# First expert layer: rows collected under the quarter tiles, quarters kept on chip; feed-forwards: two turns of hidden rows moved

## The edit

Expert layer. `y_slots` loses the two quarter tiles; the stores, their fill and the condition on them go. Rows that lie in a quarter get share 0 in the gathered sum (`base_share`). The gathers wait for the 16 full tiles only and write to a buffer that takes the place of the weight parts. For the quarters, TensorE turns one-hot rows into slots by token (`turn_slots`) and multiplies the weighted quarter output, in high and low parts, with them (`project`); VectorE adds that to the residual (`add_quads`). TensorE's order interleaves slots and back turns with the quarter halves; the last full tile's down pieces move ahead by two halves. The norm of all four token tiles is made at once behind that. The filler at the end falls from 24 to 16.

Feed-forwards. The first block's gate and up sums use two of the accumulators' banks; its hidden rows are turned after the first piece of block 1, those of the last block after the first of the two down pieces before its own, into the buffers of the inputs.

```diff
@@ experts
-        self.y_slots = nc.dram_tensor("y_slots", (18 * P, D), F32, kind="Internal").ap()
+        self.y_slots = nc.dram_tensor("y_slots", (16 * P, D), F32, kind="Internal").ap()
+            late = self.sb(ctx, "collected_rows", [P, 2 * nt, D])
+            PB = (0, 1, 6, 7, 4, 5, 2, 3)
...
                     for m in range(2, len(HALVES)):
+                        if m == 4:
+                            store(NFULL - 1)
                         sp.wait_ge(s["quad_used"], SETS.rindex(SETS[m], 0, m) + 1)
                         for q in range(4):
                             quad_refill(m, q)
-                        if m == 4:
-                            store(NFULL - 1)
-                    store(NTILE - 2)
-                    store(NTILE - 1)
...
-                    pool.wait_ge(s["stored0"], 16 * (NTILE // 2))
-                    pool.wait_ge(s["stored1"], 16 * (NTILE // 2 - 1))
-                    pool.wait_ge(s["stored_last"], 16)
+                    pool.wait_ge(s["stored0"], 16 * (NFULL // 2))
+                    pool.wait_ge(s["stored1"], 16 * (NFULL // 2))
+                    pool.wait_ge(s["used"], NPIECE)
...
                         if half == 0 and kind == "D":
                             pe.wait_ge(s["hh_done"], i + 1)
-                            pe.wait_ge(s["y_done"], 2 * i)
+                            if i == NFULL:
+                                pe.wait_ge(s["y_done"], 2 * NFULL)
+                            else:
+                                pe.wait_ge(s["quad_lo"], 2)
...
+                    def turn_slots(w):
+                        pe.wait_ge(s["slots_made"], 2 * w + 2)
...
+                        for t in range(nt):
+                            for v in range(2):
+                                nc.tensor.matmul(ps[:, RB, t * P:(t + 1) * P], onehot[:, 2 * t + v, :], self.c("ident"),
+                                                 start=(v == 0), stop=(v == 1))
+                        for q in range(2 * nt):
+                            last = nc.tensor.matmul(ps[:, XB, w:w + 1], onehot[:, q, :], share[:, q // 2, q % 2:q % 2 + 1],
+                                                    start=(q == 0), stop=(q == 2 * nt - 1))
+                        last.then_inc(s["slots_turned"], 1)
+
+                    def project(w, k):
...
+                        nc.tensor.matmul(ps[:, bank, :], yh[w][:, cols], token_of[w], start=(w == 0), stop=False)
+                        last = nc.tensor.matmul(ps[:, bank, :], yl[w][:, cols], token_of[w], start=False, stop=(w == NQUAD - 1))
...
-                    for m in range(4):
-                        quad_half(m)
+                    quad_half(0)
+                    quad_half(1)
                     turn_x(NTILE - 1)
                     for n in segment(NFULL):
                         piece(n)
+                    quad_half(2)
+                    quad_half(3)
+                    turn_slots(0)
                     turn_hidden(NTILE - 2)
-                    for m in range(4, 9):
-                        quad_half(m)
+                    quad_half(4)
+                    quad_half(5)
+                    turn_slots(1)
+                    quad_half(6)
+                    back_turn(0)
+                    quad_half(7)
+                    back_turn(1)
+                    quad_half(8)
                     turn_hidden(NTILE - 1)
-                    for m in range(9, 12):
-                        quad_half(m)
-                    back_turn(0)
-                    back_turn(1)
-                    out_totals(0)
...
+                    back_turn(2)
+                    quad_half(9)
+                    back_turn(3)
+                    quad_half(10)
+                    quad_half(11)
+                    for k in range(6):
+                        project(0, k)
+                    for k in range(6):
+                        project(1, k)
+                    for k in range(6, KD):
+                        project(0, k)
+                        project(1, k)
...
-                    self.stay_awake(0, 24)
+                    self.stay_awake(0, 16)
...
+                    def quad_lo(w):
+                        for half in range(2):
...
+                            V.scalar_tensor_tensor(out=yl[w][:, cols], in0=ps[:, DB + half, :], scalar=row_share[:, w:w + 1],
+                                                   in1=yh[w][:, cols].bitcast(F32), op0=ALU.mult, op1=ALU.subtract).then_inc(s["quad_lo"], 1)
+                    def add_quads(k):
+                        dve.wait_ge(s["projected"], k + 1)
+                        for c in range(nb):
...
+                    add(3)
+                    quad_lo(0)
+                    quad_lo(1)
+                    for k in range(KD):
+                        add_quads(k)
...
@@ feed_forward
+        XBANK = (2, 3, 0, 1, 4, 5, 6, 7)
+        def gub(b):
+            return ACC if b == 0 else 0
+            hidden_parts = lambda b: (hh[:], hl[:]) if b < BLOCKS - 1 else (xh[:, 0:2, :], xl[:, 0:2, :])
...
-                            elif j == 0:
+                            elif j == 0 and b >= 2:
                                 pe.wait_ge(s["hid_done"], 2 * b)
...
                     for b in range(BLOCKS + 1):
                         for m in segment(b):
                             piece(m)
-                        if b < BLOCKS:
+                            if m == at["GU", 1, 0]:
+                                turn_hidden(0)
+                            if m == at["D", BLOCKS - 2, 0]:
+                                turn_hidden(BLOCKS - 1)
+                        if 0 < b < BLOCKS - 1:
                             turn_hidden(b)
...
-                            if q == 0 and b:
+                            if q == (2 if b == 1 else 0) and b:
                                 hidden_hi(b - 1)
```

More of the change, by code:

```diff
@@ L1614, in experts @@
             quad_hidden = {NFULL + w: a[:].rearrange("p (k t) -> p k t", k=4) for w, a in enumerate((sparts, part))}
-            osq, odiag = onehot, part[:].rearrange("p (t n) -> p t n", t=nt)
-            ossq = self.sb(ctx, "out_rstd", [P, nt])
+            odiag = part[:].rearrange("p (t n) -> p t n", t=nt)
+            base_both = self.sb(ctx, "two_base_rows", [P, nt, 2])
+            base_share = self.sb(ctx, "two_base_shares", [P, nt, 2])
+            row_share = self.sb(ctx, "quad_row_shares", [P, NQUAD])
+            with ExitStack() as pieces:
+                wh = self.sb(pieces, "w_hi", [P, SLOTS, 1024], F32R)
+                wl = self.sb(pieces, "w_lo", [P, SLOTS, 1024], F32R)
+            late = self.sb(ctx, "collected_rows", [P, 2 * nt, D])
+            token_of = {w: a[:].rearrange("p k t -> p (k t)") for w, a in enumerate((hh, hl))}
+            yh = [xh[:, w].rearrange("p k t -> p (k t)") for w in range(NQUAD)]
+            yl = [xl[:, w].rearrange("p k t -> p (k t)") for w in range(NQUAD)]
+            PB = (0, 1, 6, 7, 4, 5, 2, 3)
             def back(t, w):
-                return third[:, w, :] if t == 2 else (xt, y)[w][:, t % 3, :]
+                return late[:, 2 * t + w, :]
             stage_rows = [xt[:, 0, :], xt[:, 1, :], y[:, 0, :], y[:, 1, :]]
@@ L1647, in store @@
                         sp.wait_ge(s["y_done"], 2 * i + 2)
[L1648 to L1652, removed]
+                        sp.dma_start(self.y_slots[i * P:(i + 1) * P, :], y[:, i % 2, :]).then_inc(s[f"stored{i % 2}"], 16)
                     def refill(kind, i, j):
@@ L1675, in quad_refill @@
                         sp.dma_start(quad_pair(SETS[m], q), panel, cond=in_use[n]).then_inc(s[f"quad_in_{SETS[m]}"], 16)
-                    for w in range(NQUAD):
-                        sp.dma_start(self.y_slots[(NFULL + w) * P:(NFULL + w + 1) * P, :],
-                                     H[:, 2 * w:2 * w + 2, :].rearrange("p k t -> p (k t)")).then_inc(s["rows_filled"], 16)
                     sp.wait_ge(s["eid_done"], 1)
@@ L1701, in _ @@
                             quad_refill(m, q)
-                        if m == 4:
-                            store(NFULL - 1)
-                    sp.wait_ge(s["rows_filled"], 16 * NQUAD)
-                    store(NTILE - 2)
-                    store(NTILE - 1)
-                    for w in range(2):
-                        sp.wait_ge(s[f"y{w}_in2"], 16)
-                    ring.load(sp, "A", len(HALVES), s["quad_used"])
+                    ring.load(sp, "A", SETS.rindex("X") + 1, s["quad_used"])
                     ring.load(sp, "B", None)
@@ L1723, in _ @@
                     pool.wait_ge(s["x_turned"], NTILE)
-                    pool.wait_ge(s["stored0"], 16 * (NTILE // 2))
-                    pool.wait_ge(s["stored1"], 16 * (NTILE // 2 - 1))
-                    pool.wait_ge(s["stored_last"], 16)
+                    pool.wait_ge(s["stored0"], 16 * (NFULL // 2))
+                    pool.wait_ge(s["stored1"], 16 * (NFULL // 2))
+                    pool.wait_ge(s["used"], NPIECE)
```

(167 more changed lines are left out.)

34 lines of the change are left out of this document (6 added, 28 removed).

## What the kernel has to compute

```python
def swiglu(x, w_gate, w_up, w_down):
    return (jax.nn.silu(x @ w_gate) * (x @ w_up)) @ w_down
# expert layer: each row gets share_0 * expert_a(row) + share_1 * expert_b(row),
#               scaled by the modulation and added to the residual, then normed
# feed-forward: h = h + 0.5 * swiglu(rms_norm(h, g), w_gate, w_up, w_down)
```

## The kernel as it stood

| | |
|---|---|
| median of 3 (lowest, highest) | 2869.0 us (2866.92, 2875.27) |
| profiled execution: time, span | 2872.41 us, 2870.6 us |
| mean granted TensorE clock | 0.958 |
| busy: PE, DVE, ACT, POOL | 92%, 57%, 42%, 9% |
| three-matmul products, 128x512: start to start | 0.23 us (timeline, 927.80 to 928.03) |
| first quarter matmul of the expert layer | 936.04 us |
| first gather of finished rows issued | 989.24 us |
| last shift of the expert layer (ACT) ends | 1033.2 us |

### One profiled run, no edit

One profiled execution on the slowest core, in us unless ns is written; L12 is line 12 of the kernel. 1 busy time (PEld: TensorE's weight loads), 2 busy tenths in 40 slices (PEclk: granted clock), 3 DMA queues, 4 the chain that ended last, 5 costly groups with the idle time before them and its releaser, 6 DMA issues. The chain is left out here.

```text
span 2870.6 us, 37971 instructions
## 1 busy us (share of the span) xinstructions
PE 2636.1 (92%) x14563; PEld 2028.9 (71%) x14563; DVE 1648.0 (57%) x2639; ACT 1205.8 (42%) x1923; POOL 258.5 (9%) x245
## 2 busy tenths in 40 slices
PE   6999978989999799988899979988899899889998
PEld 4666657767888388988433358887688788877786
DVE  3799959557998165465210045555655455567554
ACT  3323255417888243522110134443544444436543
POOL 1000028000110100052000000002000000100000
PEclk8999989999999889998999989999999999989999
DMA  7565600338999223403699955531354455321452
GB/s 285 192 233 203 223 30 1 103 123 308 412 412 367 81 107 117 147 1 96 257 386 398 384 206 187 198 115 60 125 184 176 164 188 191 124 89 59 163 180 77
DMA packets 99010, 527.44 MB, mean 184 GB/s; under 512 B 14864, under 2 KB 19344, under 8 KB 75152
## 3 DMA queue, kind: packets, MB, share of 16 engines
q1 hardware_dynamic: 92352, 506.32, 47.5%
q0 software_dynamic: 6048, 17.83, 1.8%
q10 hardware_dynamic: 432, 0.87, 0.1%
HBM read 605.18 MB, written 20.98 MB: 218 GB/s over the span
## 5 line engine op out<-in xcount | busy, mean ns | idle before, releaser
L1488 PE MATMUL ps<-w_hi,x_hi 128*128 128x512 f32 x1024 | 409.6, 400 | 7.6 <-DVE x_lo L3610 3.9
L1490 PE MATMUL ps<-w_hi,x_lo 128*128 128x512 f32 x1024 | 402.8, 393 | 0.0
L1489 PE MATMUL ps<-w_lo,x_hi 128*128 128x512 f32 x1024 | 402.8, 393 | 0.0
L1488 PEld LDWEIGHTS ps<-w_hi,x_hi 128*128 128x128 f32 x1024 | 195.0, 190 | 48.6 <-DVE w_lo L3592 5.1
L1490 PEld LDWEIGHTS ps<-w_hi,x_lo 128*128 128x128 f32 x1024 | 194.8, 190 | 42.1
L1489 PEld LDWEIGHTS ps<-w_lo,x_hi 128*128 128x128 f32 x1024 | 195.2, 191 | 39.1
L1488 PE MATMUL ps<-x_hi,w_hi 128*128 128x512 f32 (+1 forms) x512 | 203.5, 397 | 10.7 <-DVE w_lo L878 9.0
L1489 PE MATMUL ps<-x_lo,w_hi 128*128 128x512 f32 (+1 forms) x512 | 196.6, 384 | 0.0
L1490 PE MATMUL ps<-x_hi,w_lo 128*128 128x512 f32 (+1 forms) x512 | 196.4, 384 | 0.0
L1488 PE MATMUL ps<-w_hi,hidden_hi 128*128 128x512 f32 x480 | 188.5, 393 | 6.0 <-DVE hidden_lo L3597 6.0
L1490 PE MATMUL ps<-w_hi,hidden_lo 128*128 128x512 f32 x480 | 187.1, 390 | 0.0
(11 more groups left out here) (835 smaller groups left out, 5772.2 us busy)
## 6 DMA issues: line engine op xcount, KB each, us to landing
weights_A<-in_moe_gate SPq DMA_DIRECT2D x104, 512.0 KB
weights_B<-in_moe_up SPq DMA_DIRECT2D x104, 512.0 KB
weights_A<-in_ffn_gu SPq DMA_DIRECT2D x24, 2048.0 KB, 8.1
weights_B<-in_ffn_gu SPq DMA_DIRECT2D x20, 2048.0 KB, 8.1
weights_C<-in_moe_down SPq DMA_DIRECT2D x52, 512.0 KB
weights_D<-in_moe_down SPq DMA_DIRECT2D x52, 512.0 KB
weights_C<-in_ffn_down SPq DMA_DIRECT2D x24, 1024.0 KB, 7.2
second_weights<-in_moe_gate SPq DMA_DIRECT2D x44, 512.0 KB
```

The lines of the kernel that those rows point to most:

```text
L1488: nc.tensor.matmul(out, w_hi, x_hi, start=first, stop=False)
L1489: nc.tensor.matmul(out, w_hi, x_lo, start=False, stop=False)
L1490: return nc.tensor.matmul(out, w_lo, x_hi, start=False, stop=last)
```

## On the chip

Faster: a run takes 0.85% less time than it did.

| | before | after |
|---|---|---|
| median | 2867.96 us (4 runs) | 2846.55 us (4 runs, 2843.94 to 2848.12) |
| profiled execution: time, span | 2872.41, 2870.6 us | 2843.94, 2842.2 us |
| mean granted TensorE clock | 0.958 | 0.963 |

Ratio 0.9915, interval 0.9896 to 0.9934: about 24 us faster by the ratio, 21.4 by the two medians.

The account below looks back on a forecast made before the run. TensorE's order was taken to set the ends of the first expert layer and the four feed-forwards. From 2869 us, 7 and 15 were subtracted, giving 2847 us, range 2838 to 2857.

Parts of the forecast that it names:

- 7 us from the expert layer: Expert layer's end: less waiting for gathers against longer quarters; end near 1028 instead of 1035.2, 7 us gained.
- 15 from the feed-forwards: Four feed-forwards: waits of 10.4 us (first block's hidden rows) and 6.0 (last block's low half) covered, 15 us gained.
- 1 us of the longest: Feed-forwards: part of the longest wait, about 1 us, that a piece of twelve products (2.7 us) leaves uncovered.
- four back turns: Expert layer's quarters: back turns of eight at 1.97 us each, moved between the quarters, cost 8 us there.
- two sets of slots: Expert layer's quarters: turning them is 32 small matmuls at about 0.25 us, another 8 us.
- a wait of 3.6: Last tile's down half waits for DVE's last add (2.15) and two low halves, an estimated 3.6 us after the last back turn.
- 18 us more: Expert layer's quarters end about 18 us later, near 1005, from back turns, slots and the longer wait.
- 23 us: Behind the quarters: first projection 3, sixteen adds 6.4, norm steps about 5.5, scaling 4.57 + 3.22, and a last shift.
- 7 us gained: Conclusion for the expert layer: its end moves from 1035.2 to near 1028; counted as 7 in the sum.
- The way to the other side: Expert layer: late store and gathers stall TensorE some 25 us between quarters, leaving 2872 to 2880; chance of slower 0.03.

Follow-up runs that it names:

- the five executions with the changed layer: Profiled: whole change (2846.55 us), changed expert layer alone (2865.12), whole change with weights padded 32 bytes (2842.18), small buffers first (2838.84), weights padded 160 bytes (2839.12).
- all ten executions: Profiled executions of before, after, each part alone, before with either filler or shifted weights, after with 32 or 160 bytes padding or small buffers first; 2838.84 to 2879.2 us.

## Looking back

### Why the forecast's sum was right and its parts were not

The forecast was 2847 us, the kernel took 2846.55. The sum had 7 us from the expert layer and 15 from the feed-forwards; it was really some 1 to 3 and 17.5 to 21. That the two misses cancel is luck.

The main cause of the measured outcome is the feed-forwards' earlier turns. Alone they gave a ratio of 0.9945 (0.9923 to 0.9966), 17.5 us by the medians, while the changed expert layer alone gave 0.9997 (0.9984 to 1.0011).

Feed-forwards. The forecast said that TensorE's waits for the first and the last block's hidden rows, 16.4 us in all, would each be covered by a piece of twelve products, but for 1 us of the longest. They were: 1.2 us are left. The term that was mis-sized is the worth of a wait. Behind the first one, in three of four feed-forwards of the profiled execution, the granted clock fell to the lower of its two levels, 1.2 of 2.4 GHz (0.69 on the mean of the next 4 us, 1.00 after the change), and the next six to eight products started 0.43 instead of 0.23 us apart. Waits 15.2 and clock three times 1.6 make 20.0 of the 21.2 us by which the four spans shrank; the other 1.2 are not accounted for. Nor is as much again, which the second feed-forward after the change lost at its start: its clock was 0.52 from 2044.8 to 2050.0 us, and it took 190.4 us, 1.2 more than with the changed feed-forwards alone. Unchanged feed-forwards vary by 1.5 us with whether the clock falls: the first took 193.8 us where it fell and 192.3 with 1.00 behind the same wait. So this part of the gain differs from execution to execution.

Expert layer, the quarters. The forecast priced four back turns (transposes of the collected rows) at 1.97 us and two sets of slots (one-hot rows turned) at 4, plus a wait of 3.6 before the last tile's down product, where 1.3 was waited before: 18 us more. The wait was 3.66, the slots 3.6 each, the back turn 1.09. Its price had been read where the granted clock was 0.50, and it was paid between quarters at 1.00. Without the 1.3 that makes 13.9 us; the quarters grew by 15.6 (17.2 with the changed layer alone). Here too a wait cost more than its length: behind the 3.66 us the clock was 0.50 from 992.2 to 994.0 us and 0.74 for the next 2.

Expert layer, behind the quarters. 23 us were forecast from the last quarter matmul to the last shift; it was 23.3 (1000.7 to 1024.0), and the next stage began 24.7 after that matmul. Quarters and end together became 7.5 to 9.3 us shorter than before, in the five executions with the changed layer. So the 7 us were about right for the stretch that they were worked out for.

The step that failed is "7 us gained" as the whole of the layer: it took the full tiles for untouched.
The way to the other side that the forecast named, late gathers stalling the back turns, did not come: the first gather was issued at 952.7 us and its rows were being weighed at 959.6, with the first back turn at 973.3, and no back turn waited.

### What to carry to other kernels

Price an instruction at the clock of the place it moves to, and a wait of TensorE at its length plus what the clock costs behind it. When buffers are added or reordered, compare the spacing of untouched matmuls before and after: a few per cent in a long stretch can take back what the change gained, and no wait shows it. A sum that comes out right proves none of its terms; run each part alone.

### What the runs showed of the hardware

The spacing of the expert layer's three-matmul products depends on how far apart their two operands lie. In the full tiles, with the weights' parts a multiple of 256 bytes behind the activations' parts (16,384, 32,768 and 33,024 bytes), a tile took 17.70 to 17.72 us; with 32, 96 or 128 bytes more than such a multiple it took 18.10 to 18.13, whatever either part's own address. Other remainders were not tried, and the reason isn't shown.

The layer's start has two values in unchanged code, 52 and 46 us to the first product. In the profiled execution of before, the matmuls that make the row numbers for the gathers, VectorE's first low parts and GpSimd's first gather were (each from the timeline of its engine):

```profile
630.35 2.37 PE L1804 MATMUL ps<-tile_of_token,row_onehot 128*128 128x18 f32 x16 [3.90 <-DVE row_onehot L2210]
```

```profile
634.86 3.48 DVE L2071 TENSOR_TENSOR w_lo<-weights_A,w_hi 128x1024 fp32r<-128x1024 f32 x3
```

```profile
635.85 4.70 POOL L1719 DMA_INDIRECT tile_rows<-h_tok,token_of_row  x1 [118.17 <-DMA h_tok<-tile_out]
```

and after:

```profile
630.38 3.60 PE L1798 MATMUL ps<-tile_of_token,row_onehot 128*128 128x18 f32 x16 [5.19 <-DVE row_onehot L2248]
```

```profile
636.16 3.48 DVE L2109 TENSOR_TENSOR w_lo<-weights_A,w_hi 128x1024 fp32r<-128x1024 f32 x3
```

```profile
635.84 1.21 POOL L1715 DMA_INDIRECT tile_rows<-h_tok,token_of_row  x1 [118.33 <-DMA h_tok<-tile_out]
637.35 4.30 POOL L1715 DMA_INDIRECT tile_rows<-h_tok,token_of_row  x1 [0.30 <-issue]
```

The issue that falls under VectorE's subtractions takes 4.2 to 4.7 us, the one ahead of them 1.2; where it is the first gather, every tile starts later. Further on in the trace of before, a tile's gather takes 2.00 us beside one of these subtractions and 0.99 beside none. The Trainium skill, "SBUF — State Buffer", section "Who interferes with whom", says that a VectorE instruction with two SBUF inputs contends with a GpSimd instruction that reads SBUF. The subtractions have two such inputs and the gather reads its row numbers there, so these rows agree with that, 4.70 against 1.21 us. The section also tells of a probe in which such an instruction (tensor_tensor) stalled no transfer, and no run here took the subtractions away: that they are the cause is not shown.

Which of the two comes first goes with TensorE's clock in the rows above. The gather starts at the same time in both, as it waits for a transfer; the subtractions start 1.3 us earlier where the sixteen matmuls took 2.37 us, at a granted clock of 0.82 (630.2 to 632.6 us), than where they took 3.60, at 0.50 (630.5 to 634.0 us). So it is in all ten executions: 2.3 to 2.4 us in the three with a start of 52 us, 3.6 in the seven with 46. Here the faster clock goes with the longer layer; no run forced the clock either way.
